# All value projections ahead of the first queries and forget gates, and two pooling preparations moved behind later projections

### What does this kernel compute?

```python
def hgrn2_mixer(q, f_logit, i, og, lb, head_g):
    # S_t = diag(f_t) S_{t-1} + (1 - f_t) i_t^T ; o_t = S_t^T q_t   (per head)
    f = lbf + (1.0 - lbf) * jax.nn.sigmoid(f_logit.astype(f32))
    k = 1.0 - f
    logf = jnp.log(f)
    qf = jax.nn.silu(q.astype(f32))
    vf = i.astype(f32)
    ...
    ac = jnp.cumsum(to_chunks(logf, A_KDIM), axis=3)
    ...
        scores = jnp.einsum('bhtsk,bhsk->bhts', q_[:, :, :, None, :] * decay, k_)
        o = o_inter + jnp.einsum('bhts,bhsv->bhtv', scores, v_)
        S = jnp.exp(a_last[:, :, 0, :])[..., None] * S + jnp.einsum(
            'bhsk,bhsv->bhkv', k_ * jnp.exp(a_last - a_), v_)
    ...

def pool_mixer(p, w_group, scale):
    # group g: trailing mean over POOL_WINDOWS[g] = (2, 4, 8, 16) frames, minus the frame itself
    ...

def first_block(...):
    z = rmsnorm(h, norm1_g[l])
    proj = z @ w_in[l]
    q, fl, iv, og, pin, ga, gb = jnp.split(proj, SPLITS, axis=-1)
    o_a = hgrn2_mixer(q, fl + b_f[l], iv, og, lb_all[l], head_norm_g[l])
    o_b = pool_mixer(pin, w_pool[l], pool_scale[l])
    ...
```

### What was edited?

The four value tiles come first, so the order is v0 v1 v2 v3 q0 q1 f0 f1 and then the four passes as before. The weights are loaded in this order too. Values 2 and 3 go through the first rows of the two E buffers, like values 0 and 1, with a wait for the turn of values 0 or 1; the first `sub(0)` waits for the turn of all four. `pool_prep(0)` moves from behind pin2 to behind q5, and `pool_prep(1)` from behind pin3 and its weight split to behind f5, ahead of its weight split.

```diff
@@ make_plan
     n = 2
-    pair("q", A_Q, 0)
-    pair("f", A_F, 0)
     pair("v", A_V, 1)
-    pair("q", A_Q, 1)
-    pair("f", A_F, 1)
+    for p in range(2):
+        pair("q", A_Q, p)
+        pair("f", A_F, p)
@@ build_program
-        def v_rows(j):
-
-            return E[j][:, 0, :] if j < 2 else av[1][:, j - 2, :]
-
...
-        order = [(n, []) for n in (("v", 0), ("v", 1), ("q", 0), ("q", 1), ("f", 0), ("f", 1), ("v", 2), ("v", 3))]
+        order = [(("v", j), []) for j in range(4)] + [(n, []) for n in (("q", 0), ("q", 1), ("f", 0), ("f", 1))]
...
-        seq = [U(n) for n in (("v", 0), ("q", 0), ("f", 0), ("v", 2), ("q", 2), ("f", 2), ("pin", 0), ("pin", 2), ("q", 4),
+        seq = [U(n) for n in (("v", 0), ("v", 2), ("q", 0), ("f", 0), ("q", 2), ("f", 2), ("pin", 0), ("pin", 2), ("q", 4),
@@ tensor
-                    turn_values(v_rows(j), j, v_turned, v_copied, ("v", j), (0, NM))
+                    turn_values(E[j % 2][:, 0, :], j, v_turned, v_copied, ("v", j), (0, NM))
@@ scalar
                 if kind == "v":
-                    tile_free(A_(halves(v_rows(h)), src, ACT.Copy), name)
+                    if h >= 2:
+                        act.wait_ge(v_turned, h - 1)
+                    tile_free(A_(halves(E[h % 2][:, 0, :]), src, ACT.Copy), name)
@@ vector
-                            dve.wait_ge(v_turned, 2)
+                            dve.wait_ge(v_turned, 4)
...
-            turned = None
-            for name, hooks in order:
+            for idx, (name, hooks) in enumerate(order):
                 kind, h = name[0:2]
                 p, hh = h // 2, h % 2
+                if 1 <= idx <= 4:
+                    values_out(idx - 1, v_turned, v_copied, vtok1, 0, 1)
                 for step in hooks:
                     rec_step(*step)
-                if turned is not None:
-                    values_out(turned, v_turned, v_copied, vtok1, 0, 1)
-                turned = h if kind == "v" else None
...
-                if name == ("pin", 2):
+                if name == ("q", 5):
                     dve.wait_ge(spilled, 16)
                     pool_prep(0)
+                elif name == ("f", 5):
+                    pool_prep(1)
                 elif kind == "og" and 1 <= h <= 2:
                     pool_prep(h + 1)
                 elif kind == "pool":
                     pool_out(h)
                 w_low(*end_of.get(name, ()))
-                if name == ("pin", 3):
-                    pool_prep(1)
```

### Where does the old version spend its time?

The page is one execution under the profiler, slowest core; times in us unless marked ns, Lnnn a source line. Parts: engine busy times, 40 slices in busy tenths (PEclk is TensorE's granted clock), DMA queues, the critical chain, the costliest instruction groups (busy, mean ns, idle before and its releaser), DMA issues.

```text
span 1590.6 us, 24006 instructions
## 1 busy us (share of the span) xinstructions
PE 1543.4 (97%) x10287; PEld 1355.9 (85%) x10287; DVE 838.1 (53%) x1234; ACT 694.4 (44%) x1036; POOL 3.6 (0%) x16
## 2 busy tenths in 40 slices
PE   7999999999999999999999899999998999999998
PEld 7999999999998998997888677778898787778888
DVE  6467766644655565653344576542222555644343
ACT  5555666654343222222323655542222766643232
POOL 0000000000000000000000000000000000000000
PEclk9999999999999999999999999999999999999999
DMA  6212112113332222222224100123231111122322
GB/s 226 81 56 85 54 54 65 57 41 135 106 107 80 89 97 93 93 93 88 93 84 116 27 27 1 54 80 106 80 106 54 54 54 54 54 64 83 106 80 80
DMA packets 130542, 125.46 MB, mean 79 GB/s; under 512 B 20170, under 2 KB 128485, under 8 KB 130053
## 3 DMA queue, kind: packets, MB, share of 16 engines
q1 hardware_dynamic: 129956, 120.36, 24.0%
q0 software_dynamic: 464, 3.56, 0.6%
q10 hardware_dynamic: 16, 0.00, 0.0%
HBM read 119.66 MB, written 4.26 MB: 78 GB/s over the span
## 4 chain that ended last, share of the span: by engine, by line
PE 86%; DVE 6%; ACT 4%; issue 3%; DMA 0%; SPq 0%; DVEq 0%; ACTq 0%
PE PS L840 73%; PE PS L952 3%; PE PS L1164 2%; DVE wlo L1785 2%; PE PS L1109 2%; PE PS L1129 2%; DVE small L2302 1%; ACT Pm L1295 1%; ACT xka L1295 1%; ACT whi L1295 0%; PE PS L1114 0%; PE PS L1141 0%; DMA xt<-in_x 0%; PE PS L1115 0%; PE PS L964 0%
## 5 line engine op out<-in xcount | busy, mean ns | idle before, releaser
L840 PE MATMUL PS<-zhi,whi 128*128 128x258 f32 (+2 forms) x1872 | 488.0, 320 | 11.8 <-DVE zlo L1831 3.1
L840 PE MATMUL PS<-zlo,whi 128*128 128x258 f32 (+2 forms) x1872 | 476.3, 314 | 0.0
L840 PE MATMUL PS<-zhi,wlo 128*128 128x258 f32 (+2 forms) x1872 | 475.6, 314 | 0.0
L840 PEld LDWEIGHTS PS<-zhi,whi 128*128 128x128 f32 x1872 | 309.4, 190 | 38.0 <-issue 10.4
L840 PEld LDWEIGHTS PS<-zhi,wlo 128*128 128x128 f32 x1872 | 308.2, 190 | 21.8
L840 PEld LDWEIGHTS PS<-zlo,whi 128*128 128x128 f32 x1872 | 308.2, 190 | 19.0
L1785 DVE TENSOR_TENSOR wlo<-raw,whi 128x2048 fp32r<-128x2048 f32 (+2 forms) x114 | 247.7, 2174 | 125.2 <-ACT whi L1295 124.8
L1295 ACT ACTIVATE whi<-raw 128x2048 fp32r<-128x2048 f32 (+2 forms) x114 | 207.4, 1819 | 157.3 <-DMA raw<-in_w_up 56.7
L1295 ACT ACTIVATE Pm<-PS,small 128x144 f32<-128x144 f32 (+3 forms) x128 | 68.7, 540 | 78.3 <-DVE small L2302 78.3
L2302 DVE TENSOR_REDUCE small<-PS 128x1 f32<-128x144 f32 (+3 forms) x128 | 62.5, 502 | 37.5 <-PE PS L1116 36.8
L840 PE MATMUL PS<-ghi,whi 128*128 128x512 f32 x176 | 70.4, 400 | 2.2 <-DVE glo L2197 2.2
(11 more groups left out here) (351 smaller groups left out, 2167.0 us busy)
## 6 DMA issues: line engine op xcount, KB each, us to landing
raw<-in_w_in SPq DMA_DIRECT2D x50, 1024.0 KB, 5.2
raw<-in_w_up SPq DMA_DIRECT2D x22, 1024.0 KB, 5.1
raw<-in_w_out SPq DMA_DIRECT2D x8, 1024.0 KB, 5.2
raw<-in_w_down SPq DMA_DIRECT2D x8, 1024.0 KB, 5.1
raw<-in_w_br_mla SPq DMA_DIRECT2D x4, 1024.0 KB, 5.3
raw<-in_w_br_fox SPq DMA_DIRECT2D x4, 1024.0 KB, 5.1
raw<-in_w_down SPq DMA_DIRECT2D x4, 768.0 KB, 4.6
hspill<-hT SPq DMA_DIRECT2D x1, 2112.0 KB, 7.5
```

The source lines that it names most:

```text
L840: ins = mm(o_, l_, r_, start=first, stop=last)
```

### How fast was the old version?

| | before |
|---|---|
| median of 3 runs | 1589.4 us (1587.95 to 1592.37) |
| the profiled execution, time and span | 1592.37 us, 1590.6 us |
| TensorE busy | 1543.4 us (97%) |
| VectorE busy | 838.1 us (53%) |
| ScalarE busy | 694.4 us (44%) |
| chain that ended last | TensorE 86%, VectorE 6%, ScalarE 4%, issue 3% |
| VectorE busy from 120 to 140 us, and from 180 to 200 us | 18.13 us and 18.08 us of 20 |
| TensorE busy from 60 to 80 us | 20.00 us of 20 |

### What did the forecast say?

TensorE, busy for 97% of the span, was taken to bound the kernel, so the change could only add or remove its waits. The terms 3.3 + 4.2 + 0.3 - 0.4 = 7.4 us gave 1597 us, range 1593 to 1601.5 us.

### Faster or slower?

The kernel now needs 0.62% more time.

| | before | after |
|---|---|---|
| median | 1589.47 us (4 runs, 1587.95 to 1592.37) | 1599.33 us (4 runs, 1597.05 to 1603.14) |
| ratio, 95% interval | | 1.0062 [1.0038, 1.0087]: 9.9 us slower |
| the same, measured again beside 17 runs of before | 1587.33 us | 1600.93 us, 1.0077 [1.0063, 1.0092] |
| profiled execution: time, span | 1592.37 us, 1590.6 us | 1599.54 us, 1597.7 us |
| TensorE busy | 1543.4 us | 1544.7 us |

The account below looks back on a forecast made before the run.

Parts of the forecast that it names:

- The first wait: Before step 0 of pass 0: only q2 (5.77 us) covers 9.1 us of work behind f1, so TensorE waits about 3.3 us.
- The second wait: Before step 4 of pass 1: group 1's preparation, 3.7 us on VectorE, becomes waiting in whole length, atop 0.67 us already there.
- delayed sigmoids: Pass 1, with group 1's preparation at its new place: delayed sigmoids may add half a microsecond.
- the other preparation: Group 0's preparation, one addition shorter, moved behind q5, where spare time was put at about its length: adds 0.3 us.
- the places that the preparations left: Old places of both preparations: they held TensorE up hardly at all, so 0.4 us comes back.
- The rival: Pass 1: VectorE's lead swallows most of the second wait; about 1592.5 us, not slower; chance of within 0.3%: 0.18.

### Why the prediction held in direction and range, and what its sum lacked

The main cause: the change takes cover away from VectorE's work at two places, so that TensorE waits 3.36 us ahead of the first recurrence step and 4.40 instead of 0.67 us ahead of step 4 of the second pass, and each wait is followed by a stretch at half the clock, of some 6.8 us each in the profiled execution. Taken between fixed instructions of TensorE, the stages with the two waits grew by 3.44 and 3.74 us and the stages behind them by 2.47 and 2.59 us, together 12.24 us of 1589, or 0.77%; measured by whole runs it was 0.62% [0.38, 0.87] and, again, 0.77% [0.63, 0.92].

- *The first wait was forecast at 3.3 us*, as the 9.1 us from f1's sigmoid to the decayed keys, less the 5.8 us of q2. It was 3.36 us. Both could be read from the trace before, although the work there was hidden: the durations of each part stay, only the cover goes. What had to be left out of the count was the time from 63.80 to 72.96 us of the kernel before, in which VectorE waited 6.16 us for the values' turn, copied a part of them out and split another weight.
- *The second wait was forecast to grow by 3.7 us*, the length of the moved preparation, since TensorE was waiting at this step already. It grew by 3.73 us. An existing wait, here of only 0.67 us, says that the work waited for is the last to arrive, and that an insertion ahead of it finds no slack.
- *Three small terms were wrong.* Half a microsecond for delayed sigmoids and 0.3 us for the other preparation did not come: from step 0 to step 4 of the second pass the stage grew by 3.74 us, the second wait and no more. The other preparation only used up room: ScalarE's idle time ahead of f4's sigmoid shrank from 1.44 to 0.39 us. Nor did the places that the preparations left give 0.4 us back: with them moved alone it was 68.20 us from step 0 of the first pass to step 0 of the second, against 68.17 before. Together they put only 0.4 us too much into the sum: 0.5 + 0.3 - 0.4.
- *The term that was missing is the clock.* The sum of 7.4 us priced a wait at its own length. With matmuls that nobody reads put into both waits, the two steps came just as late, the granted clock stayed at 1.0 and the stages behind were those of before (68.20 and 40.21 us, against 70.64 and 42.79 in the changed kernel). So the waits without the half clock come to 7.2 us, near the forecast, and the half clock added 5.1 us, over two thirds as much again. The Trainium skill (TensorE: Matmul & The Clock Gate, section Part 1, The HAM clock gate) says that the slow clock is the default state, which activity lifts; this case's trace agrees: 0.50 behind an idle of 3.36 us, 1.0 where the same time was filled with matmuls. The trace of before held a sign of it: its first projection came behind an idle of 3.11 us, and its pairs of matmuls took 0.64 us at first and 0.40 us from 21 us on. That the range, which ended at 1601.5 us, still held is in part luck: 12.24 us on top of the 1589.4 us known beforehand are 1601.6 us, and the first comparison came out at 9.9 us.
- *The rival, that VectorE would enter the second pass with a lead and swallow most of the second wait,* (1592.5 us) did not happen. The room that the two preparations left in the first pass, 2.9 and 3.7 us, became waiting: VectorE waits 3.32 and 3.96 us for TensorE's steps, where before it waited 0.34 and 0.40 us. The second of these waits, before and after:

```profile
134.03 0.68 DVE L1953 COPY scT<-PS 64x512 f32<-64x512 f32 x1 [0.40 <-PE PS L952]
```

```profile
137.79 0.68 DVE L1950 COPY scT<-PS 64x512 f32<-64x512 f32 x1 [3.96 <-PE PS L947]
```

Nor does the second pass begin with a lead: TensorE's first step there has the same 0.46 us of waiting for ScalarE before and after. And VectorE works its list in order: the Trainium skill (the same page, section Architectural detail) calls VectorE's queue strictly first in, first out, and the trace agrees: the first subtraction's operand was ready at 72.26 us, and it started at 74.36 us, as the weight split ended. With the split moved behind it, the wait fell from 3.36 to 1.41 us.

With the split moved and the preparations put back, the new order was 0.13% [0.01, 0.24] slower than before, which covers the 1.41 us that are left of the first wait. So no further cause is needed.

### What carries over to other kernels?

When an order changes, ask for each hidden piece of work what still covers it, add up its durations without the gaps in which it waited for something else, and subtract the new cover; here this gave the first wait and the growth of the second within 0.1 us. On this otherwise dense TensorE the waits of 3.36 and 4.40 us then cost their own length and 1.5 to 3.3 us more, at the half clock, so small work of another engine should not stand between a projection and the step that needs it: moving one weight split of 2.27 us behind the decayed keys took 1.95 us off the wait and 2.4 us off the stage behind it. And compare stages between fixed instructions rather than spans, which here differed by 5 us from the change's own effect.

### What was not expected of the hardware?

The price of the half clock is not a constant: behind the waits of 3.36 us the stage grew by 1.5, 2.5 and 2.7 us, and behind those of 4.40 us by 2.5 to 2.7 us in three traces and by 3.3 us in the fourth. The difference lies in how long the clock stayed at 0.50: about 3.4 us where it cost 1.5, about 6.8 us where it cost 2.5 to 2.7, and about 10.2 us where it cost 3.3 (in the changed kernel with the weight split put later, where TensorE was as densely busy behind the wait as in the others). What sets this length stays open.

Nor is a long idle needed each time: the trace of before has some 3.4 us at the half clock from 253 us on, with no wait longer than 0.7 us close ahead of it (48 matmuls in 7.33 us, +1.5 us), and the second trace of the changed kernel has one behind an idle of 1.94 us that ends at 32 us, while idles of 1.85, 1.76 and 1.41 us in other traces left the clock at 1.0. What decides in these short cases stays open too; the two new waits, of 3.36 and 4.40 us, brought it in all five traces that left one unfilled.
